# Reordering products, moving sums and the group root around a chunked scan, and the units at two feed-forward entries

## The edit

In the output projection behind the scan the products of unit 0 come in a new order, and VectorE makes its moving sums kind by kind instead of tile by tile. The roots of the second token half are spread behind the first product alone, and all four groups' squares of that half are summed ahead of it. In the scan's last steps the reciprocal and the scaled rows move, and PSUM banks are dealt out anew. The barrier ahead of the scan goes, and the transposes of the time steps run inside the last unit of the input projection. In both feed-forward blocks products 0 and 1 of unit 1 come ahead of the rest of unit 0, and the gate rows of both units are scaled by the root after unit 1. The diff, cut:

```diff
         EARLY = [(0, 0), (0, 1), (1, 0), (1, 1)] + [(u, j) for u in range(2) for j in range(2, 7)]
-        early_at = {(U_SSD_OUT + u, j): n for n, (u, j) in enumerate(EARLY)}
+        EARLY_SSD = [(0, 0), (1, 0), (0, 1), (1, 1)] + [(0, j) for j in (4, 6, 3, 5, 2)] + [(1, j) for j in range(2, 7)]
+        early_at = {(u0 + u, j): n for u0, order in [(U_SSD_OUT, EARLY_SSD)] + [(u0, EARLY) for u0 in U_FFN]
+                    for n, (u, j) in enumerate(order)}
...
         def bank_of(u, j):
             if u < U_NSA_OUT:
                 return (7 * u + j) % 6
             if (u, j) in early_at:
-                return (unit_at[U_SSD_OUT] + early_at[u, j]) % 8
-            return (unit_at[u] + j + (2 if j >= 2 and u in (U_NSA_IN, U_SSD_IN) + U_FFN else 0)) % 8
+                n = early_at[u, j]
+                return (unit_at[pair_of(u)] + n + (2 if n >= 4 and pair_of(u) in U_FFN else 0)) % 8
+            return (unit_at[u] + j + (2 if j >= 2 and u in (U_NSA_IN, U_SSD_IN) else 0)) % 8
...
@@ -386,7 +392,7 @@
 
             a11, a12, a21, a22 = a
             if user is not None:
-                pool.wait_ge(f_mm, multiplied(user, 4))
+                pool.wait_ge(f_mm, max(multiplied(user, 3), multiplied(user, 4)))
...
+                    if v == 0 and j >= 3:
+                        pe.wait_ge(f_sums, 4 * u + {3: 2, 4: 2, 5: 3, 6: 4}[j])
+                    elif v == GU_UNITS and j >= 3:
+                        pe.wait_ge(f_sums, 4 * u + (2 if j == 3 else 4))
+                    elif j == 3:
+                        pe.wait_ge(f_sums, 4 * u + 4)
+                    first = product(pe, u, j, a, b, KH if gu else FH, before)
+                    if j == (4 if v == GU_UNITS else 3) and (v % 2 or not gu):
+                        first.then_inc(w_used, 2 if gu else 4)
+
+                for v, j in EARLY:
+                    one(v, j)
+                for v in range(2, UNITS_L):
+                    for j in range(7):
+                        one(v, j)
...
+                    if v == 1:
+                        copy_product(act, act_do, u0 + v, 2, seven_regs[1])
                     if v < GU_UNITS and v % 2:
                         for x in range(2):
                             act.wait_ge(g_took, f0 + v - 1 + x + 1)
                             act_do(act.activation(ffn_c[:, 0, x], ffn_c[:, 0, x], ACT.Silu), silu)
-                    copy_product(act, act_do, u0 + v, 2, seven_regs[1])
+                    if v != 1:
+                        copy_product(act, act_do, u0 + v, 2, seven_regs[1])
...
-                                 (lambda: norm.invert(dve, do)) if v == 0 else None)
+                    sum_products(dve, do, u0 + v, seven_regs, c[:, 0], c[:, 1])
...
-                    for x in range(2):
-                        do(dve.tensor_tensor(c[:, x], c[:, x], rstd, ALU.mult), g_took if v % 2 == 0 else None)
+                    if v == 1:
+                        norm.invert(dve, do)
+                        for x in range(2):
+                            do(dve.tensor_tensor(ffn_c[:, 0, x], ffn_c[:, 0, x], rstd, ALU.mult), g_took)
+                    if v != 0:
+                        for x in range(2):
+                            do(dve.tensor_tensor(c[:, x], c[:, x], rstd, ALU.mult), g_took if v % 2 == 0 else None)
...
+        def step_turns(pe):
+
+            claim(pe, STEP_BANK, dt_turned, 1)
+            pe.wait_ge(dt_ready, 1)
+            for c in range(QT):
+                for w, src in enumerate((acT, dtT, teT)):
+                    last = pe.transpose(ps[:, STEP_BANK, (3 * c + w) * SH:(3 * c + w + 1) * SH], src[0:SH, c * P:(c + 1) * P],
+                                        ident[0:SH, 0:SH])
+            last.then_inc(dt_mm, 1)
...
                     first = product(pe, u, j, a, b, KH)
+                    if i == ZS + XS - 1 and j == 3:
+                        step_turns(pe)
                 first.then_inc(w_used, 1)
-
-            pe.wait_ge(f_added, 5 * U_SSD_OUT)
-            pe.wait_ge(f_copied, 2 * U_SSD_OUT)
-            pe.wait_ge(dt_ready, 1)
-            pe.wait_ge(r_raw, CT)
-            for c in range(QT):
-                for w, src in enumerate((acT, dtT, teT)):
-                    last = pe.transpose(ps[:, 0, (3 * c + w) * SH:(3 * c + w + 1) * SH], src[0:SH, c * P:(c + 1) * P],
-                                        ident[0:SH, 0:SH])
-            last.then_inc(dt_mm, 1)
-            meet(pe, 3)
+            pe.wait_ge(r_out, CT)
...
                 if i:
                     finish(i - 1)
+            act.wait_ge(dt_mm, 2)
+            turned = ps[:, STEP_BANK, 0:QT * 96].rearrange("p (c w h) -> p c w h", c=QT, w=3)
+            do(act.activation(tok, turned, ACT.Copy), dt_turned)
             finish(ZS + XS - 1)
-            act.wait_ge(dt_mm, 2)
-            turned = ps[:, 0, 0:QT * 96].rearrange("p (c w h) -> p c w h", c=QT, w=3)
-            do(act.activation(tok, turned, ACT.Copy))
-            meet(act, 3)
...
                     dve.wait_ge(dt_ecum, 1)
                     do(dve.tensor_tensor(teT[s32], teT[s32], dtT[s32], ALU.mult), dt_ready)
-            meet(dve, 3)
+            dve.wait_ge(dt_mm, 2)
         DVE.append(p7_dve)
 
         def p7_pool(pool):
@@ -2581,8 +2614,10 @@
                             state_rows(2 * n + x + 2)
...
+        t_bank = {use: (4, 6, 0, 1)[n % 4] for n, use in enumerate(uses)}
+        Y_BANK, OFF_BANK = 2, 3
         assert len(t_bank) == len(uses)
 
...
-            return 2 + k % 2
+            return (5, 7)[k % 2]
...
-            group_squares_on(pe, 1, (0, 1))
+            group_squares_on(pe, 1, range(GROUPS))
...
+                if t == N_STEPS:
+
+                    do(act.activation(cbm_s[:, 0:1], eps, ACT.Sqrt))
...
+            dve.wait_ge(z_done, ST)
             mask_cb(0)
...
-            for t in range(N_STEPS + 1):
...
-                if t + 1 < N_STEPS:
-                    weights(2 * t + 2)
-                if t == H0_SPREAD:
-                    normed(0)
-                    normed(1)
-                if t < N_STEPS:
-                    take_y(t)
+                if t == H0_SPREAD - 1:
+                    invert_on(dve, do, 0)
+                weights(2 * t + 2)
+                take_y(t)
                 if own_at(t) is not None:
                     sample_own(own_at(t), 2)
-                if t + 1 < N_STEPS:
-                    weights(2 * t + 3)
-                if t == H0_SPREAD - 1:
-                    invert_on(dve, do, 0)
-                if t == H0_SPREAD + 1:
-                    normed(2)
-                    normed(3)
+                weights(2 * t + 3)
...
+            gate(H0_SPREAD - 1)
+            take_state(H0_SPREAD - 1)
+            normed(0)
+            take_y(H0_SPREAD)
+            gate(H0_SPREAD)
+            take_state(H0_SPREAD)
+            normed(1)
+            normed(2)
+            invert_on(dve, do, 1)
+            normed(3)
...
         def p9_dve(dve):
             do = dve_do
-            invert_on(dve, do, 1)
+            def scaled_half(j):
+                if j % 4 == 0:
+                    dve.wait_ge(g_sp, GROUPS + j // 4 + 1)
+                do(dve.scalar_tensor_tensor(xc[:, j, n2], xc[:, j, n2], ssm_norm[:, j:j + 1],
+                                            ps[:, root_bank(j // 4), 0:HALF], ALU.mult, ALU.mult), g_out)
+
+            los, his = [xc[:, kt] for kt in range(KT)], [xc[:, KT + kt] for kt in range(KT)]
+            for kt, lo in enumerate(los):
+                scaled_half(kt)
+                do(dve.tensor_tensor(y_t1[:, kt], lo[:, n2], lo[:, n1], ALU.subtract), f_turns)
             for kt in range(KT):
-                for j in (kt, KT + kt):
-                    dve.wait_ge(g_sp, GROUPS + j // 4 + 1)
-                    do(dve.scalar_tensor_tensor(xc[:, j, n2], xc[:, j, n2], ssm_norm[:, j:j + 1],
-                                                ps[:, root_bank(j // 4), 0:HALF], ALU.mult, ALU.mult), g_out)
-                lo, hi = xc[:, kt], xc[:, KT + kt]
-                do(dve.tensor_tensor(y_t1[:, kt], lo[:, n2], lo[:, n1], ALU.subtract))
-                do(dve.tensor_tensor(y_t2[:, kt], hi[:, n2], y_t1[:, kt], ALU.subtract))
+                scaled_half(KT + kt)
+            for kt, hi in enumerate(his):
+                do(dve.tensor_tensor(y_t2[:, kt], hi[:, n2], y_t1[:, kt], ALU.subtract), f_turns)
+            for lo, hi in zip(los, his):
+                do(dve.tensor_tensor(lo[:, n2], hi[:, n2], lo[:, n2], ALU.subtract), f_turns)
+            for kt, hi in enumerate(his):
                 do(dve.tensor_tensor(y_t4[:, kt], hi[:, n1], y_t2[:, kt], ALU.subtract), f_turns)
-
-            for kt in range(KT):
-                lo, hi = xc[:, kt], xc[:, KT + kt]
-                do(dve.tensor_tensor(lo[:, n2], hi[:, n2], lo[:, n2], ALU.subtract), f_turns if kt == KT - 1 else None)
             for i in range(4):
                 c = ffn_c[:, i % 2]
```

(131 more changed lines are left out.)

11 lines of the change are left out of this document (4 added, 7 removed).

## The program it belongs to

```python
def rms_norm(x, g):
    return x * lax.rsqrt(jnp.mean(x * x, axis=-1, keepdims=True) + 1e-6) * g

def swiglu(h, w_gate, w_up, w_down):
    return (jax.nn.silu(h @ w_gate) * (h @ w_up)) @ w_down

# ssd_layer, behind the scan: y (tokens, 2048), z from the input projection
gated = (y + xh * d_skip) * jax.nn.silu(z)
gated = rms_norm(gated.reshape(b, t, 4, 512), norm_w.reshape(4, 512)).reshape(b, t, 2048)
out = gated @ w_out                     # 2048 -> 1024
...
# each layer
x += mixer(rms_norm(x, g_mix)); x += swiglu(rms_norm(x, g_ffn), ...)
```

## Baseline

| what | value |
| --- | --- |
| median time, 3 runs | 2317.47 us (2316.64 to 2322.97) |
| profiled execution, own time | 2316.88 us |
| its span | 2315.2 us |
| TensorE (PE) busy | 2170.0 us, 94% |
| VectorE (DVE) busy | 1323.0 us, 57% |
| GpSimd (POOL) busy | 799.6 us, 35% |
| ScalarE (ACT) busy | 519.2 us, 22% |
| chain that ended last | PE 74%, DVE 13%, issue 5% |
| granted TensorE clock, mean | 0.961 |

### Profiler output for the unedited kernel

How to read it: one execution, slowest core, us unless ns; L and a number is a source line. 1 busy time by engine, 2 the same in 40 slices (tenths; PEclk the granted TensorE clock), 3 DMA queues, 4 the chain that set the end, 5 groups by cost and what they waited for, 6 DMA issues and landing times.

```text
span 2315.2 us, 33747 instructions
## 1 busy us (share of the span) xinstructions
PE 2170.0 (94%) x11958; PEld 1712.9 (74%) x11958; DVE 1323.0 (57%) x2172; ACT 519.2 (22%) x1197; POOL 799.6 (35%) x702
## 2 busy tenths in 40 slices
PE   8999899997898679999999999999987999999999
PEld 6867677875675457888887878887555878888877
DVE  4457788655774135556642178877986345556312
ACT  2202102104685212111100032233670021111000
POOL 3331000003002743434334245554882433434242
PEclk8999999987898889999999999999997999999999
DMA  4235433304013961711112312221431111122122
GB/s 170 73 110 155 131 119 105 115 13 147 19 38 107 346 231 55 253 74 73 73 50 100 123 61 73 81 85 61 164 147 52 76 73 73 73 89 83 50 77 87
DMA packets 87735, 236.59 MB, mean 102 GB/s; under 512 B 11441, under 2 KB 60722, under 8 KB 73234
## 3 DMA queue, kind: packets, MB, share of 16 engines
q1 hardware_dynamic: 66722, 191.97, 23.2%
q0 software_dynamic: 7024, 29.90, 3.9%
q10 hardware_dynamic: 13824, 12.59, 1.7%
HBM read 217.95 MB, written 23.73 MB: 104 GB/s over the span
## 4 chain that ended last, share of the span: by engine, by line
PE 74%; DVE 13%; issue 5%; POOL 2%; ACT 2%; POOLq 2%; SPq 1%; ACTq 0%; DMA 0%; DVEq 0%
PE ps L340 57%; PE ps L1008 6%; PE ps L1523 2%; PE ps L1536 1%; PE ps L1556 1%; POOLq L1840 1%; DVE sbuf L2534 1%; PE ps L921 1%; SPq L848 1%; PE ps L570 1%; PE ps L1411 1%; DVE sbuf L1156 1%; DVE sbuf L1165 1%; DVE sbuf L1164 1%; DVE sbuf L1162 1%
## 5 line engine op out<-in xcount | busy, mean ns | idle before, releaser
L340 PE MATMUL ps<-sbuf 128*128 128x272 f32 x6048 | 1414.6, 396 | 40.4 <-issue 11.1
L340 PEld LDWEIGHTS ps<-sbuf 128*128 128x128 f32 x6048 | 1156.6, 192 | 297.0 <-issue 20.6
L390 POOL TENSOR_TENSOR sbuf<-sbuf 128x512 f32<-128x512 f32 (+2 forms) x90 | 135.4, 1505 | 736.9 <-PE ps L340 521.7
L359 ACT ACTIVATE sbuf<-ps 128x272 f32<-128x272 f32 x180 | 71.6, 398 | 1118.0 <-PE ps L340 1086.2
L1008 PE MATMUL ps<-sbuf 128*128 128x256 f32 (+1 forms) x1280 | 298.0, 392 | 5.8 <-ACT sbuf L1086 5.0
L1008 PEld LDWEIGHTS ps<-sbuf 128*128 128x128 f32 x1280 | 243.7, 192 | 57.9 <-ACT sbuf L1086 5.4
L370 DVE TENSOR_TENSOR sbuf<-sbuf,ps 128x272 f32<-128x272 f32 x90 | 39.4, 438 | 252.4 <-PE ps L340 251.5
L399 POOL TENSOR_TENSOR sbuf<-sbuf 128x512 f32<-128x512 f32 (+2 forms) x90 | 142.0, 1577 | 7.8 <-PE ps L340 1.0
L396 POOL TENSOR_TENSOR sbuf<-sbuf 128x512 f32<-128x512 f32 (+2 forms) x90 | 136.2, 1513 | 12.3 <-DVE sbuf L407 5.3
L391 POOL TENSOR_TENSOR sbuf<-sbuf 128x512 f32<-128x512 f32 (+2 forms) x90 | 134.4, 1493 | 7.1
L378 DVE TENSOR_TENSOR sbuf<-sbuf,ps 128x272 f32<-128x272 f32 x90 | 39.4, 438 | 126.3 <-PE ps L340 125.5
(11 more groups left out here) (372 smaller groups left out, 2238.1 us busy)
## 6 DMA issues: line engine op xcount, KB each, us to landing
sbuf<-w_gu SPq DMA_DIRECT2D x44, 1024.0 KB, 4.9
sbuf<-w_down SPq DMA_DIRECT2D x32, 704.0 KB, 5.3
sbuf<-cmp_pages SPq DMA_DIRECT2D x160, 128.0 KB, 2.4
sbuf<-w_ssd_in SPq DMA_DIRECT2D x20, 1024.0 KB, 4.8
sbuf<-cmp_pages ACTq DMA_DIRECT2D x96, 128.0 KB, 3.0
sbuf<-w_nsa_in SPq DMA_DIRECT2D x9, 1024.0 KB, 4.9
sbuf<-sel_k SPq DMA_DIRECT2D x64, 128.0 KB, 2.7
sbuf<-sel_v SPq DMA_DIRECT2D x64, 128.0 KB, 4.7
```

Of the source, the lines that this page charges most:

```text
L340: last = pe.matmul(ps[:, bank_of(u, j), 0:HALF], a[:, kt * P:(kt + 1) * P], b[:, kt], start=kt == 0, stop=kt == kts - 1)
L359: do(act.activation(dst, bank_in(u, j), ACT.Copy), f_copied)
L390: do(pool.tensor_tensor(sv[:, 0], a21, a22, ALU.add), f_sums)
```

## A guess before measuring

The prediction took TensorE to bound the stretch, its idle gaps and slow-clock stretches reaching the end undiluted. Feed-forward entries 10.2, scan's entry 1.2 and scan's end 16 made about 27 us less: 2290 us, range 2283 to 2299.

## On the chip

Change in run time: -1.5%.

The changed kernel takes 2282.58 us (median of 4 runs, 2279.9 to 2284.51) against 2317.05 us before (2314.2 to 2322.97): 34.5 us less, ratio 0.9853 with a 95% interval of 0.9836 to 0.987.

What follows compares the result with a forecast made beforehand.

Steps and rivals of the forecast that it cites:

- the waits at their entries: Both feed-forward entries: covering 7.5 us of waits for weight sums and 2.7 us for moving sums saves 10.2 us.
- The scan's end: Scan's end and output projection: 3.5 + 6.2 + 7 - 1, about 16 us less, the largest term.
- The reciprocal of the group root: First root spread at the scan's end: its 7.6 us wait hides, ScalarE's decays then delay results; about 3.5 us back.
- The new stall behind a later copy: Output projection: unit 1's third product finds its bank behind a later copy, costing about 1 us.
- An earlier first product and less time at the lower clock: Output projection behind the scan: the two together give 7 us more.
- the waits for moving sums: Output projection's products behind the first: each kind of moving sum is ready before its product, closing 6.2 us.
- The scan's entry: Meeting ahead of the scan: costs 1.9 us, of which 1.2 counted as gain since ScalarE still finishes gate rows.
- The way to a slower kernel that was feared: Nine reordered products stay at the lower clock, 3 us more each, 27 us; 2325 us in all; chance of slower 0.02.
- the late root: Part of the slower case: with 27 us of lower clock and the new stall it makes 2325 us; no own size.

## Looking back

### Why the gain was larger than forecast

**The main cause.** The largest part of the 34.5 us lies in the two feed-forward blocks. With that part alone on the old kernel the time fell by 18.6 us (ratio 0.9928, 0.9906 to 0.9951), and the blocks were 10.8 and 9.2 us shorter in the trace, within 0.1 us of what the whole change took from them. In the traces the scan's end with the output projection gave another 11.6 us and the scan's entry 2.4; no run timed these parts each by itself.

**The step that failed: the feed-forward blocks were priced by the waits at their entries alone.** The forecast took 10.2 us for them, the waits of each block's first unit for weight sums and moving sums. The sum that the traces give is 20.1: those 10.2, less 2.3 for a new wait of 1.2 us in each block, plus 6.2 from the second unit of each down projection, plus 6.0 of matmuls less slowed. The last two were left out.

- *The early release.* The diff also released the weight buffers of each block's first down unit two products sooner, and the forecast gave it no time. The view put the gaps of 3.0 and 3.9 us in the second down units down to "issue", but they were the end of a chain: release, load, four weight sums of 3.2 us, product 3, which needs those sums. With this one thing alone on the old kernel the time fell by 7.6 us and the gaps to 0.4; with it put back in the changed kernel they returned as 2.9 and 3.0 us.
- *The clock behind a gap.* In the blocks a gap was priced by its length. With the old order put back at the entries of the changed kernel the blocks grew by 6.6 and 7.1 us, of which waits were 4.0 each; the rest, 2.6 and 3.0, was TensorE busier for as many matmuls. In the old first block the stretch of 12 us that held the entry's gap of 3.8 us had a granted clock of 0.72, and it was 1.00 in the changed kernel, where the gap is 1.2. The price is not fixed: behind the same waits at the entry of the old kernel's second block the clock stayed at 1.00, and with the early release put back one gap of 2.9 us cost nothing behind it and one of 3.0 cost 1.8.

**The scan's end was forecast too high, 16 against 11.6.** The reciprocal of the group root, hidden behind earlier work, gave back 3.8 us by the second root spread (a wait of 7.6 became waits of 0.7, 2.4 and 0.7), forecast 3.5. The new stall behind a later copy was forecast at about 1 and is 1.1. An earlier first product and less time at the lower clock were forecast at 7, which is also what is left of the 11.6 when the other terms are taken out; no run measured it apart, but the trace has TensorE 4.1 us less busy there, and a wait of 3.6 ahead of the first product is gone. What failed was that the new order would close the waits for moving sums, 6.2 us: 4.3 remained. The projection's second set of weight sums now ran beside the last moving sums, and eight that take 0.44 us each took 11.9 us in all. With GpSimd held until they were made, each took 0.44 again, those waits were gone, and the stage was 4.6 us shorter in the trace; the time of the whole did not change beyond its scatter (2283.04 us).

**The scan's entry was forecast too low, 1.2 against 2.4.** Of the 1.9 us that TensorE waited at the barrier the forecast kept back 0.7 for ScalarE's last rows, and it did not count a wait of 0.6 ahead of the transposes. Both waits are gone, and the scan from there on took 116.1 us before and 116.0 after, so nothing was kept back; with the feed-forward part alone, and the barrier kept, it still took 274.2 us up to the scan. The barrier also went with a lower clock behind it: with it the granted clock was 0.72 in the first 6 us of the old kernel's scan, and 0.50 in the first 18 us of two others, whose scans took 5.2 us longer; without it the clock was 1.00 there in all five traces. How often this happens was not measured.

So the total came nearer than its largest term: 10 us too little for the blocks and 1.2 for the scan's entry were partly made up by 4.4 too much for the scan's end. That is luck.

**The way to a slower kernel that was feared**, the lower clock through all nine reordered products, did not come: 114 of their 144 matmuls took 26.39 us, 0.23 each, at a granted clock of 1.00. Only those around the waits for moving sums were slow: the last ten took 0.40 each. Its 2325 us is not worked out in full: 27 us on top of 2290 makes 2317, and the late root that should bring the rest was given no price.

**Open.** With both feed-forward parts put back in the changed kernel it was only 7.6 us faster than before, and 18.6 and 7.6 do not reach 34.5. Against the changed kernel's, that trace lost 5.1 us in the scan, with two stretches of 6 us at a granted clock of 0.50, and 2.7 at the scan's end, besides 22.9 in the blocks; and the run with the feed-forward part alone had lost 5.2 in the scan behind the barrier. That is most of what is missing in these traces, but one trace of a kernel does not tell how often its scan meets the lower clock, and the ten runs with both put back lie 16 us apart. So what the part around the scan is worth is not settled.

### What to carry to other kernels

Price every edit of a diff, also the one line that moves a release: follow it through load, sums and the product that waits, and do not take a gap marked "issue" as one that nothing can close. A gap ahead of dense matmuls can cost more than its length, here up to 3.0 us more and sometimes nothing, so give it a range. When sums are moved to another time, look at what the neighbour engine adds in that time.

### What the runs showed of the hardware

VectorE is held up when it adds from SBUF while GpSimd does: a VectorE add of 128x272 with both operands in SBUF took 0.44 us alone and up to 2.48 beside GpSimd's adds, which hardly changed themselves (2.35 us alone, 2.40 to 2.43 there). Operations of VectorE with one operand in PSUM did not slow. Two that started within one add of GpSimd, in the changed kernel's second block:

```profile
2163.19 3.16 POOL L396 TENSOR_TENSOR sbuf<-sbuf 128x1408 f32<-128x1408 f32 x1 [10.86 <-DMA sbuf<-w_down]
2163.34 0.44 DVE L385 TENSOR_TENSOR sbuf<-sbuf,ps 128x272 f32<-128x272 f32 x1
2163.81 2.85 DVE L387 TENSOR_TENSOR sbuf<-sbuf 128x272 f32<-128x272 f32 x1
```

The page before hinted at it: its row of L381, with both operands in SBUF, has 1113 ns in the mean where that of L378, of the same size with one in PSUM, has 438. The Trainium skill, "SBUF — State Buffer", section "SBUF: two separate sides", says that the two engines share a port pair as an exclusive lock, which a VectorE operation with two SBUF inputs needs against a GpSimd operation that reads SBUF. The trace agrees: of the eight slowed moving sums the first four started 2.5 us apart (1759.81, 1762.33, 1764.83, 1767.33), one for each add of GpSimd, and the four behind its last add took 0.44 us each.

The same scan met the lower of the clock's two levels in some executions and not in others. In the changed form it took 115.9 to 116.0 us in four traces, with a granted clock of 1.00 in every stretch of 6 us, and 121.1 in one, with 0.50 in two of them. TensorE had been busy 4.85 us in the 6 us ahead of the first of these, and 4.85 or 4.86 at the same place in the four others. In the old form it took 116.1, 121.3 and 121.3 us, and there the clock fell at the start, behind TensorE's waits of 0.6 us and, at the barrier, 1.9: to 0.72 in the first 6 us of the one and 0.50 in the first 18 of the two others.
